# A hybrid decoder step on one core: another order of copies, rotations, exponentials and final states around the attention heads

### Which function is being tuned?

```python
def even_mixer(h, pos, kv_window, ssm0, ...):
    q, k, v, u = jnp.split(h @ w_in, [...], axis=-1)
    q = rope_partial(rmsnorm(q.reshape(bsz, L, 8, 64), g_q), pos)
    k = rope_partial(rmsnorm(k.reshape(bsz, L, 2, 64), g_k), pos)
    attn = banded_attention(q, k, v, sinks)        # the samples: sink_attention over the cache
    # s5_mixer: a complex scan sr, si over time, then
    #   y = sr @ c_re - si @ c_im + d_skip * u;  g = gelu(y)
    #   ssm_out = g * sigmoid(g @ w_glu + b_glu)
    mixed = jnp.concatenate([attn, ssm_out], axis=-1)
    return mixed @ w_out, k_all[:, -128:], v_all[:, -128:], sr[:, -1], si[:, -1]

def swiglu(h, wg, wu, wd):
    return (jax.nn.silu(h @ wg) * (h @ wu)) @ wd
```

### What was edited?

In the even mixer TensorE makes the first sample scores in unit 6, and the last gated product in unit 7 ahead of that unit's values; around the second sample unit the panel pieces are cut otherwise. ScalarE copies the first S5 outputs between the first and the second exponentials, copies the sample band in unit 1, makes three Gelus in unit 2 and the fourth in unit 3, and takes the fourth sigmoid inside unit 7. VectorE makes the first maxima ahead of the last rotation product (`rotated(4)`), rotates q (`rope(3)`, `rope(4)`) after the copies of units 0 and 1, makes the final states in unit 2, and from unit 3 on normalises the next unit before the maxima after it. In the feed-forward ScalarE's order for the third unit is unrolled and changed.

```diff
 # TensorE, even mixer
             if u < 6:
                 scores(u + 2)
+            if u == 6:
+                sample_scores(0)
             if u == 7:
-                sample_scores(0)
+                gated(3)
             values(u)
...
-        gated(3)
         sample_scores(1)
...
-        panel(EVEN_OUT + 1, 0, 3, a=y, order=order)
+        panel(EVEN_OUT + 1, 0, 1, a=y, order=order)
         sample_transposes(1)
+        panel(EVEN_OUT + 1, 1, 3, a=y, order=order)
+        sample_values(1)
         panel(EVEN_OUT + 1, 3, 4, a=y, order=order)
-        sample_values(1)
 # ScalarE, even mixer
+        def gelu(m):
+            act.wait_ge(S["up"], 2 * m + 2)
+            act.activation(B.up[m][:], B.up[m][:], ACT.Gelu).then_inc(S["gelu"], 1)
         exps(0)
+        take_outputs(0)
         exps(1)
-        act.wait_ge(S["cache"], 48)
-        act.copy(B.sband[:], B.sband_in[:]).then_inc(S["parts"], 1)
         for u in range(8):
-            if u < 4:
+            if 0 < u < 4:
                 take_outputs(u)
             elif u >= 5:
                 sigmoids(u - 5)
             if u != 4:
                 take_probs(u)
+            if u == 3:
+                gelu(3)
+            if u == 7:
+                sigmoids(3)
             high_out(u)
             if u >= 5:
                 high_s5(u - 5)
-            if u < 6:
+            if u < 7:
                 exps(u + 2)
-            if u == 3:
-                for m in range(4):
-                    act.wait_ge(S["up"], 2 * m + 2)
-                    act.activation(B.up[m][:], B.up[m][:], ACT.Gelu).then_inc(S["gelu"], 1)
-        exps(8)
-        sigmoids(3)
+            if u == 1:
+                act.wait_ge(S["cache"], 48)
+                act.copy(B.sband[:], B.sband_in[:]).then_inc(S["parts"], 1)
+            if u == 2:
+                for m in range(3):
+                    gelu(m)
         high_s5(3)
 # VectorE, even mixer
-        rotated(4)
-        dve.wait_ge(S["ssq"], 5)
+        dve.wait_ge(S["swap"], 5)
         norm(ps[:, 4, 8:42], slice(0, P), slice(8, 42), 3)
...
         maxima(0)
+        rotated(4)
         maxima(1)
         normed(0)
-        rope(3)
         for u in range(8):
...
-            if u >= 5:
-                glu_out(u - 5)
             take_probs(u)
             if u < 4:
                 take_columns(u)
-            if u == 0:
-                rope(4)
-            if u < 6:
+            if u < 2:
+                rope(3 + u)
+            if u >= 5:
+                glu_out(u - 5)
+            if u >= 3:
+                normed(u + 1)
+            if u < 7:
                 maxima(u + 2)
-            if u == 7:
-                maxima(8)
             low_out(u)
...
-            if u < 7:
+            if u < 3:
                 normed(u + 1)
-            if u == 0:
+            if u == 2:
                 finals()
             if u >= 5:
                 low_s5(u - 5)
-            if u in (4, 5):
-                split_lo_of(dve, 6 + u)
-        normed(8)
+            if u == 4:
+                split_lo_of(dve, 10)
+            if u == 7:
+                split_lo_of(dve, 11)
         glu_out(3)
         low_s5(3)
+        maxima(9)
         take_probs(8)
-        maxima(9)
         normed(9)
 # ScalarE, feed-forward (the unrolled order of unit 2; before, the loop began at unit 2)
         high24(2)
+        copy_a1(2)
         silu_upper(1)
+        silu_lower(1)
+        high22(2)
+        copy_v(2)
+        hidden_high(PLAIN + 1)
+        high11(3)
+        high12(3)
+        copy_p5(2)
+        high31(3)
+        copy_u3(2)
+        high24(3)
+        silu_upper(2)
...
-            for u in range(max(u0, 2), u1):
+            for u in range(max(u0, 3), u1):
```

### What did one profiled run look like?

The page is one execution under the profiler, slowest core; times in us unless marked ns, Lnnn a source line. Parts: engine busy times, 40 slices in busy tenths (PEclk is TensorE's granted clock), DMA queues, the critical chain, the costliest instruction groups (busy, mean ns, idle before and its releaser), DMA issues. The chain is left out here.

```text
span 1290.5 us, 24016 instructions
## 1 busy us (share of the span) xinstructions
PE 1256.0 (97%) x9787; PEld 1204.6 (93%) x9787; DVE 885.4 (69%) x1362; ACT 583.7 (45%) x1050; POOL 152.8 (12%) x154
## 2 busy tenths in 40 slices
PE   7999889999999999999999999999999999999998
PEld 6987667999999999999999999999999999999998
DVE  5889774779757874786863434386798478747853
ACT  6433453245535552464434344642455246534542
POOL 3990001600000000002500000015100000000000
PEclk9999899999999999999999999999999999999999
DMA  7457010342332323232252122123523323242323
GB/s 186 117 66 157 21 54 5 95 122 75 106 111 76 101 76 112 77 97 77 78 145 53 53 67 69 52 70 112 148 75 91 109 73 108 74 128 83 99 63 106
DMA packets 235365, 115.69 MB, mean 90 GB/s; under 512 B 35124, under 2 KB 233224, under 8 KB 235224
## 3 DMA queue, kind: packets, MB, share of 16 engines
q1 hardware_dynamic: 232840, 113.46, 32.0%
q10 hardware_dynamic: 2416, 0.70, 0.5%
HBM read 107.77 MB, written 7.38 MB: 89 GB/s over the span
## 5 line engine op out<-in xcount | busy, mean ns | idle before, releaser
L2211 PE MATMUL ps<-ff_xh,ff_h 128*128 128x272 f32 x720 | 208.4, 289 | 3.9 <-ACT ff_a L2611 2.8
L2212 PE MATMUL ps<-ff_xl,ff_h 128*128 128x272 f32 x720 | 208.7, 290 | 0.0
L2213 PE MATMUL ps<-ff_xh,ff_l 128*128 128x272 f32 x720 | 207.7, 288 | 0.0
L2211 PEld LDWEIGHTS ps<-ff_xh,ff_h 128*128 128x128 f32 x720 | 135.7, 188 | 5.6 <-issue 3.9
L2213 PEld LDWEIGHTS ps<-ff_xh,ff_l 128*128 128x128 f32 x720 | 135.6, 188 | 0.0
L2212 PEld LDWEIGHTS ps<-ff_xl,ff_h 128*128 128x128 f32 x720 | 135.2, 188 | 0.0
L2108 DVE TENSOR_TENSOR wlo<-wraw,whi 128x1024 fp32r<-128x1024 f32 (+1 forms) x60 | 74.0, 1233 | 26.1 <-ACT whi L2103 25.7
L3024 PE MATMUL ps<-xh,whi 128*128 128x272 f32 x400 | 87.1, 299 | 0.0
L2103 ACT CAST whi<-wraw 128x1024 fp32r<-128x1024 f32 (+1 forms) x60 | 59.9, 998 | 59.6 <-PE ps L2213 59.4
L2211 PE MATMUL ps<-ff_xh,ff_tails 128*128 128x272 f32 x288 | 83.2, 289 | 0.0
L2212 PE MATMUL ps<-ff_xl,ff_tails 128*128 128x272 f32 x288 | 83.1, 289 | 0.0
(11 more groups left out here) (636 smaller groups left out, 3532.7 us busy)
## 6 DMA issues: line engine op xcount, KB each, us to landing
ff_raw<-in_w_up SPq DMA_DIRECT2D x72, 256.0 KB, 3.3
ff_raw<-in_w_gate SPq DMA_DIRECT2D x72, 256.0 KB, 4.3
wraw<-in_w_down SPq DMA_DIRECT2D x64, 256.0 KB, 3.1
wraw<-in_w_in_odd SPq DMA_DIRECT2D x48, 256.0 KB, 3.1
wraw<-in_w_down SPq DMA_DIRECT2D x32, 192.0 KB, 2.7
wraw<-in_w_in_even SPq DMA_DIRECT2D x20, 256.0 KB, 4.6
wraw<-in_w_gate SPq DMA_DIRECT2D x16, 256.0 KB, 3.2
wraw<-in_w_up SPq DMA_DIRECT2D x16, 256.0 KB, 3.0
```

The costliest lines, as they stand in the source:

```text
L2211: pe.matmul(out, hi, xh, start=first, stop=False, skip_group_check=onto)
L2212: pe.matmul(out, hi, xl, start=False, stop=False, skip_group_check=onto)
L2213: return pe.matmul(out, lo, xh, start=False, stop=last, skip_group_check=onto)
```

### How long did it take before?

| what | value |
|---|---|
| time, median of 3 runs | 1294.43 us (1294.43 to 1296.52) |
| profiled execution, its own time | 1292.33 us |
| its span | 1290.5 us |
| TensorE matmul busy | 1256.0 us (97%) |
| VectorE busy | 885.4 us (69%) |
| ScalarE busy | 583.7 us (45%) |
| mean granted TensorE clock of the span | 0.996 |
| granted clock, 130 to 140 us | 0.66 |
| granted clock, 140 to 220 us | 1.00 |

### Did it help?

The kernel now needs 0.87% less time.

| | before | changed |
|---|---|---|
| time, median of 4 runs | 1294.43 us (1293.45 to 1296.52) | 1283.12 us (1281.95 to 1284.59) |
| ratio, with its 95% interval | | 0.9913 (0.9894 to 0.9932) |
| profiled execution: own time, span | 1292.33 us, 1290.5 us | 1284.59 us, 1282.7 us |

The kernel became 11.3 us faster; the interval is 8.8 to 13.7 us. The page of the changed kernel: the span, TensorE's busy time, and the granted clock in 40 equal slices.

A forecast was written before the change was run, and what follows sets the result against it. TensorE, busy 1256.0 of 1290.5 us, was taken as the bound, so only its idle and slow-clock time could return. Terms of 5, 3 and 2 us summed to 10 us off 1294.4 us: 1284.5 us, range 1280 to 1290 us.

The forecast's parts named there:

- First heads, 5 us forecast: Attention heads, units 0 and 1: output-copy waits of 1.9 and 1.1 us, 0.5 us and most of 2 us slow clock return.
- Final states and three Gelus now precede the fourth output copies and cost about 1 us there; the earlier normalisation takes that back: Attention heads, fourth output copies: about 1 us lost, regained from the rest of the 3.4 us wait for scaled probabilities.
- Last heads, 3 us forecast: Last attention heads: sample scores fill a 1.7 us gap, the 0.9 us sample-exponentials wait shrinks; with smaller waits 3 us.
- the 1.7 us gap: Last attention heads: TensorE's 1.7 us wait for transposed probabilities, which the sample scores were to fill.
- Feed-forward, 2 of 2.8 us forecast: Feed-forward: ScalarE's copy goes ahead of the Silu, worth 2 us of two waits of 1.4 us.
- The path to the other side, 1296 us: Heads and feed-forward: stalls drop the clock and new waits match those removed, about 1296 us; slower by over 0.2%, chance 0.03.

The follow-up runs named there:

- the first heads alone: Kernel before with only output copies, q's rotation, first maxima, band copy, Gelus and final states reordered as in the change; 1289.00 us against 1293.45 us, ratio 0.9958.
- the last heads alone: Kernel before with only sample scores, last gated product, normalisation from unit 3 and the sample chain moved as in the change; 1290.59 us against 1293.45 us, ratio 0.9979.
- the first experiments: Runs of feed-forward order, even mixer, first heads and last heads, each changed alone against the kernel before (1293.45 us); 1290.83, 1288.51, 1289.00 and 1290.59 us.

### Why the time came out near the forecast, and where the sum behind it was wrong

The main cause: TensorE was 97% busy, and three sets of its waits were removed without opening others of the same size. The kernel went from 1294.43 to 1283.12 us, 11.3 us (interval 8.8 to 13.7 us). In the traces units 0 and 1 of the attention heads became 4.8 us shorter, the stretch from the first gated product to the feed-forward 2.3 us, and each of the two feed-forwards 2.0 us; 2.2 us were lost in between. Each part was also run by itself, against 1293.45 us for the kernel before on that chip: by the ratios the first heads alone gained 5.4 us (1289.00 us), the last heads alone 2.7 us (1290.59 us), and the feed-forward order alone 3.2 us (1290.83 us). The ratios multiply to 0.9912, and the whole measured 0.9913. So within their intervals the parts add up. The forecast was 1284.5 us, 10 us off. Its total was right, its terms less so.

*First heads, 5 us forecast: right.* It said that the output copies would no longer queue behind q's rotation, the second exponentials and the final states, and that part of the slow clock behind those waits would return. In the traces units 0 and 1 took 18.2 us instead of 23.0 us, 4.8 us. Their waits fell from 5.0 to 1.5 us; the rest, about 1.3 us, is an estimate of what the clock gave back. It returned only in part: from 130 to 140 us it was 0.66 of full speed before and 0.84 after. With the same even mixer and the old feed-forward order, in a trace where it stayed at 1.00, these units took 16.7 us.

*"Final states and three Gelus now precede the fourth output copies and cost about 1 us there; the earlier normalisation takes that back": the wrong step.* The cost in unit 3 was sized about right: 1.2 us, with a wait of 1.05 us. Putting the Gelus back where they were left that wait at 1.1 us, for VectorE instead of ScalarE; so the final states hold it without the Gelus, and two engines were late by nearly the same time. It is the 1.1 us wait that the final states caused in unit 1 before: their move took the wait along, and the sum counted its end as a gain and its return as a cost that would be taken back. Another 0.5 us was put at nothing: the band copy, moved to the end of unit 1, delays ScalarE's third output copy in unit 2 (read from the order in the trace; no run moved it back). Together units 2 and 3 took 17.1 us instead of 15.3 us. And nothing came back: the stretch behind, up to the first gated product, went from 8.3 to 8.7 us. The earlier normalisation removed a 1.3 us wait in unit 4 (0.5 us, for another releaser, is left there), but in VectorE's order it now stands ahead of the copies of the final states, which the first gated product needs: that wait grew from 0.4 to 1.7 us. With the first heads changed and the normalisation in its old place, the stretch took 7.7 us.

*Last heads, 3 us forecast: 2.3 us.* Sample scores filled the 1.7 us gap and the waits of 0.8 and 0.9 us went, as said; a new 1.7 us wait ahead of the sample values was the part not priced.

*Feed-forward, 2 of 2.8 us forecast: too small, and its reason was wrong.* It took the wait as the price of one copy standing behind a Silu. The order as a whole gave 2.0 us in each layer. But with that copy alone moved ahead, TensorE waited 3.6 us for the second copy, where it had waited 2.8 us for the first and 0.4 us for the second, and the second feed-forward took 325.6 us, as before (325.5 us). One copy moved only handed the wait on to the next one in ScalarE's queue. In the whole order the second copy, too, goes ahead of the high parts for the next unit, and no wait for either copy shows; which of its moves pays was not taken apart further.

So the forecast was too favourable by 2.2 us in the middle of the heads and by 0.7 us in the last ones, and too low by 2 us in the feed-forwards, and these nearly cancelled: that the total came so close is partly luck. These stretches add up to 8.9 us; the rest of the 11.3 us lies within its interval and is not put down to any of them.

*The path to the other side, 1296 us, did not come about.* It had the late Gelus and final states, later weight splits and the sample chain open waits as long as those removed. The waits of 1.1 us in unit 3 and 1.7 us ahead of the sample values did open, but the feed-forward's waits did not come back in another place, and the clock did not fall in unit 3 (1.00 from 140 to 160 us in the changed kernel's trace).

*What the pair of profiles alone would have told wrongly.* The spans differ by 7.8 us, not 11.3 us. The unchanged mLSTM took 362.6 us in the profile after and 359.7 us in the one before, because its clock fell to 0.69 from 820 to 830 us. The profile before held 0.9 us from one late weight transfer in the first feed-forward.

### What carries over to other kernels?

Where one engine is busy nearly all the time, its list of waits is the budget of a change in order; but a wait names only the last releaser. Look at what every other input of that instruction ended at, and at the next instruction in the late engine's queue, before pricing a move: here two engines were late together once, a full queue moved its wait from the first copy to the second, and the final states took their 1.1 us wait along from unit 1 to unit 3. Judge a part by landmarks in its own stretch, and check unchanged stretches for luck first.

### What did the runs show of the hardware?

The granted clock fell in unchanged mLSTM code in some executions and not in others. From 820 to 830 us it was 0.69 in the changed kernel and 0.59 to 0.79 in those with the even mixer, the first heads or the feed-forward order alone; with the copy alone it was 0.58 from 830 to 840 us; and it was 1.00 in the kernel before, in the one with only the last heads changed and in the changed kernel with the Gelus back. In the changed kernel TensorE was 100% busy in those 10 us, and 98.8% in the 10 us ahead of them; the kernel before was 98.6% busy from 820 to 830 us and 100% around them, and its clock did not fall. The stretch took 362.6 to 364.2 us with the fall and 359.6 to 359.7 us without. The Trainium skill (TensorE: Matmul & The Clock Gate, Part 1, What's actually happening) says of a kernel's start that the number of slow matmuls varies between runs of one kernel. These traces show runs that differ, but in the middle of the kernel, of which that passage does not speak. Why the clock falls at that place at all stays open.

The table load ahead of the Gelus took 1.28 us. The Trainium skill (ScalarE: Activation LUTs, What ACT_TABLE_LOAD costs) gives 1283 ns for it, which agrees, and a drain of some 1380 ns with it, which does not show here: the load starts 0.02 us after the exponentials' last instruction ends, and the first Gelu 1.29 us after the load does.

The 25 runs of the kernel before on the chip of the first experiments lay between 1290.53 and 1297.41 us, a spread of 6.9 us, more than any single part is worth.
